# A new order of work in the prologue and the mixer, and a gain row spread over the partitions by TensorE

### What is the reference?

```python
h = x
h = h + 0.5 * rms_norm(swiglu(rms_norm(h, ffn1_norm_pre), ffn1_w1, ffn1_w2), ffn1_norm_post)
h = h + rms_norm(token_mixer(rms_norm(h, mix_norm_pre), w_in, ...), mix_norm_post)
h = h + 0.5 * rms_norm(swiglu(rms_norm(h, ffn2_norm_pre), ffn2_w1, ffn2_w2), ffn2_norm_post)
h = h + rms_norm((p @ w_ple_proj) * sigmoid(rms_norm(h, ple_norm_pre) @ w_ple_gate), ple_norm_post)
```

### What does the change do?

Five things change.

1. The gain of the first norm comes as one row of 4 KB (`gain_row`), first in SP's queue. TensorE multiplies a column of ones by it, in two float32 matmuls of 512 columns, and VectorE's norms read the result, GAIN_0, in PSUM. POOL sets the ones.
2. Prologue: TURNS has another order (S2 ahead of the last S3, S4 last), ScalarE makes norms 4 to 7 in one run, the keeps and remainders follow the new order, POOL makes S4 instead of VectorE, and its sum T4 comes after that. The loads of the convolution's rows go ahead of S1 in POOL's queue.
3. The turn of the convolution's rows goes ahead of P3 of unit 0, and the copy of it into the new part of VectorE's stream that is written out for unit 0: outputs of unit 0, items and sums of unit 1 in another order. `outs_x` is cut in two (`outs_x`, `outs_halves`). ScalarE's stream for unit 0 is written out too.
4. Mixer, VectorE: the split of B_MQ+2 and the remainder of token block 4 go ahead; the scan of the backward rows and the subtraction after it (`gates_dve_back`) go behind the second key convolution; the splits of B_SIG+3 and B_SIG+4 go into the third one.
5. Mixer, others: B_SIG+4 is split by VectorE instead of POOL; POOL waits for the lo parts of the gate rows before it splits B_SIG+5; `sig_pe(4)` goes ahead of the weights on TensorE, and B_SIG+4's hi ahead of the last key head's copy on ScalarE.

```diff
-POOL_LO_SIG = tuple(B_SIG + n for n in (0, 1, 2, 4)) + tuple(range(B_SIG + 5, B_UT + SPLIT, 2))
+POOL_LO_SIG = tuple(B_SIG + n for n in (0, 1, 2)) + tuple(range(B_SIG + 5, B_UT + SPLIT, 2))
...
-    [("A22", 0), ("S1", 0), ("A22", 1), ("S1", 1), ("S3", 0), ("A22", 2), ("S1", 2), ("S3", 1), ("A22", 3), ("S1", 3),
-     ("S3", 2), ("S3", 3)] + [(x, b) for x in ("S2", "S4") for b in range(4)]
+    [("A22", 0), ("S1", 0), ("S3", 0), ("A22", 1), ("S1", 1), ("A22", 2), ("S3", 1), ("A22", 3), ("S1", 2), ("S3", 2),
+     ("S1", 3), ("S2", 0), ("S2", 1), ("S3", 3), ("S2", 2), ("S2", 3)] + [("S4", b) for b in range(4)]
...
+        GAIN_0 = ps[1][:, :]
+
+        def gain_pe(pe):
+            pe.wait_ge(gain_in, 16)
+            pe.wait_ge(eps_ready, 3)
+            for n in range(2):
+                cols = slice(n * HALF, (n + 1) * HALF)
+                mm = nc.tensor.matmul(GAIN_0[:, cols], ones[:, :], gain_row[:, cols], start=True, stop=True)
+            mm.then_inc(rows_turned, 1)
...
@@ start_act @@
             norm(5)
-            keep(8, 9)
+            norm(6)
+            norm(7)
             p1_keep(act, 0)
-            keep(9, 10)
-            norm(6)
-            keep(10, 13)
-            norm(7)
+            keep(8, 15)
             item_hi_act(act, 2)
-            keep(13, 20)
-            item_hi_act(act, 3)
+            keep(15, 18)
...
+            item_hi_act(act, 3)
+            keep(18, 23)
+            item_hi_act(act, 4)
             p5_keep(act, 0)
-            item_hi_act(act, 4)
-            keep(20, 24)
+            keep(23, 26)
+            item_hi_act(act, 5)
             p7_keep(act, 0)
-            item_hi_act(act, 5)
-            keep(24, 28)
+            keep(26, 28)
             item_hi_act(act, 6)
@@ start_dve @@
-                                               in1=gain_0[:, :], op0=ALU.mult, op1=ALU.mult).then_inc(u0_made, 1)
+                                               in1=GAIN_0, op0=ALU.mult, op1=ALU.mult).then_inc(u0_made, 1)
...
-            dve.wait_ge(gain_in, 16)
+            dve.wait_ge(rows_turned, 1)
...
             norm(5)
-            rest(8, 10)
             norm(6)
-            rest(10, 13)
             norm(7)
+            rest(8, 12)
+            s2(0)
+            rest(12, 15)
+            s2(1)
             item_lo_dve(dve, 2)
-            rest(13, 15)
-            s2(0)
-            rest(15, 17)
-            s2(1)
-            rest(17, 20)
+            rest(15, 18)
+            s2(2)
+            rest(18, 19)
             item_lo_dve(dve, 3)
-            s2(2)
             s2(3)
-            rest(20, 24)
+            rest(19, 23)
             item_lo_dve(dve, 4)
-            for b in range(4):
-                s4(b)
-            rest(24, 28)
+            rest(23, 26)
+            item_lo_dve(dve, 5)
+            rest(26, 28)
+            item_lo_dve(dve, 6)
@@ start_pool @@
             unit_sums(pool, nc.gpsimd, 0, SUMS[:3])
+            pool.dma_start(vec_rows[0:KD, :], t["conv_b"].rearrange("a (k p) -> (a k) p", p=P)).then_inc(vecs_in, 16)
+            pool.dma_start(vec_rows[KD:KD * (TAPS + 1), :], t["conv_w"].rearrange("a c (k p) -> (a c k) p", p=P)
+                           ).then_inc(vecs_in, 16)
             for b in range(4):
                 s1(b)
                 s3(b)
-                if b == 1:
-                    unit_sums(pool, nc.gpsimd, 0, SUMS[3:])
+            for b in range(4):
+                s4(b)
+            unit_sums(pool, nc.gpsimd, 0, SUMS[3:])
@@ ffn1_pe @@
+            gain_pe(pe)
             start_turns(pe, 0, 8)
             product_pe(pe, 0, "P1")
             start_turns(pe, 8, 10)
             product_pe(pe, 0, "P2")
-            start_turns(pe, 10, 20)
+            start_turns(pe, 10, 23)
             product_pe(pe, 0, "P5")
-            start_turns(pe, 20, 24)
+            start_turns(pe, 23, 26)
             product_pe(pe, 0, "P7")
-            start_turns(pe, 24, 28)
-            for product in FIRST_ORDER[4:]:
-                product_pe(pe, 0, product)
+            start_turns(pe, 26, 28)
+            product_pe(pe, 0, "P6")
+            product_pe(pe, 0, "P4")
+            pe.wait_ge(vecs_in, 32)
+            pe.wait_ge(ulo0, len(TURNS))
+            nc.tensor.transpose(VEC_ACC, vec_rows[:, :], ident[0:KD * (TAPS + 1), 0:KD * (TAPS + 1)]
+                                ).then_inc(rows_turned, 1)
+            product_pe(pe, 0, "P3")
@@ ffn1_act @@
+            for i in range(4):
+                item_hi_act(act, PRODUCTS + i)
+            p1_keep(act, 1)
+            item_hi_act(act, PRODUCTS + 4)
+            gates_act_unit(act, 0, 0)
+            gates_act_unit(act, 0, 1)
+            item_hi_act(act, PRODUCTS + 5)
+            for u in range(1, UNITS):
...
@@ ffn1_dve @@
+            outs(0)
+            lo(PRODUCTS)
+            outs_x(0)
+            sums(1, SUMS[:1])
+            lo(PRODUCTS + 1)
+            lo(PRODUCTS + 2)
+            dve.wait_ge(rows_turned, 2)
+            nc.vector.tensor_copy(vecs[:, :], VEC_ACC).then_inc(vecs_ready, 1)
+            lo(PRODUCTS + 3)
+            outs_halves(0)
+            outs_last(0)
+            sums(1, SUMS[1:3])
+            lo(PRODUCTS + 4)
+            sums(1, SUMS[3:])
+            lo(PRODUCTS + 5)
+            for u in range(1, UNITS):
...
@@ gpsimd @@
             pool.dma_start(window[:, :], table("window")).then_inc(window_in, 16)
-            for b in POOL_LO_SIG[3:6]:
+            pool.wait_ge(row_dve, ROW_STEPS + 2)
+            for b in POOL_LO_SIG[3:5]:
                 split_lo_pool(pool, b)
             pool.wait_ge(arg_done, VB)
             pool.dma_start(mlstm_gain[:, :], row("mlstm_norm")).then_inc(mgain_in, 16)
-            for b in POOL_LO_SIG[6:]:
+            for b in POOL_LO_SIG[5:]:
@@ sync @@
+            sp.dma_start(gain_row[:, :], t["ffn1_norm_pre"][0:1, :]).then_inc(gain_in, 16)
             load_x(0)
-            sp.dma_start(gain_0[:, :], row("ffn1_norm_pre")).then_inc(gain_in, 16)
             load_x(1)
@@ scalar @@
             gates_parts_act(act)
-            splits(B_SIG + 3)
+            splits(B_SIG + 4)
             keys_left(act, 3)
@@ vector @@
             post_norm(dve, 7)
+            splits(B_MQ + 2)
             mix_add(dve, 6)
             mix_add(dve, 7)
-            splits(B_MQ + 2)
+            mix_rest(dve, 4)
             pre_norm(dve, 6)
             splits(B_MQ + 3)
             pre_norm(dve, 7)
-            mix_rest(dve, 4)
...
             convolve_keys(dve, 1)
+            gates_dve_back(dve)
             splits(B_SIG)
...
-            convolve_keys(dve, 2)
-            splits(B_SIG + 3)
+            convolve_keys(dve, 2, lambda n: splits(B_SIG + 1 + n) if n in (2, 3) else None)
             gates_parts_dve(dve)
@@ tensor @@
-            for m in range(4):
+            for m in range(5):
                 sig_pe(pe, m)
...
-                for m in {4: (4,), 7: (5,), 8: (6, 7)}.get(v, ()):
+                for m in {6: (5,), 8: (6, 7)}.get(v, ()):
```

More of the change, by code:

```diff
@@ L215, in build @@
         junk0 = at("junk0", 132, [P, 2, D], BF16)
-        gain_0 = at("gain_0", 136, [P, D])
+        gain_row = at("gain_row", 136, [1, D])
+        ones = at("ones", 140, [1, P])
         tmp = at("tmp", 128, [P, GROUP, S])
@@ L1023, in ffn1_act @@
         def ffn1_act(act):
-            for u in range(UNITS):
+            for i in range(4):
[6 more added lines that the diff above has]
+            for u in range(1, UNITS):
                 ahead = PRODUCTS * (u + 1)
-                if u:
+                if u > 1:
                     p1_keep(act, u)
-                    item_hi_act(act, PRODUCTS * u + 6)
+                item_hi_act(act, PRODUCTS * u + 6)
                 item_hi_act(act, ahead)
-                if u:
-                    p5_keep(act, u)
+                p5_keep(act, u)
                 for i in range(1, 4):
                     item_hi_act(act, ahead + i)
-                if u:
-                    p7_keep(act, u)
+                p7_keep(act, u)
                 item_hi_act(act, ahead + 4)
@@ L1098, in sums @@
                     unit_sums(dve, nc.vector, u, names)
-            for u in range(UNITS):
+            outs(0)
[14 more added lines that the diff above has]
+            for u in range(1, UNITS):
                 ahead = PRODUCTS * (u + 1)
-                if u == 0:
-                    lo(5)
                 lo(PRODUCTS * u + 6)
                 lo(ahead)
-                if u:
-                    halves(u - 1)
-                else:
-                    dve.wait_ge(vecs_turned, 1)
-                    nc.vector.tensor_copy(vecs[:, :], VEC_ACC).then_inc(vecs_ready, 1)
+                halves(u - 1)
                 sums(u + 1, SUMS[:1])
@@ L1533, in key_silu, with convolve_keys @@
             nc.scalar.activation(keys[:, h, :, :], keys[:, h, :, :], ACT.Silu).then_inc(keys_ready, 1)
-        def convolve_keys(dve, h):
+        def convolve_keys(dve, h, between=lambda n: None):
             dve.wait_ge(key_left, h + 1)
```

(8 more changed lines are left out.)

24 lines of the change are left out of this document (11 added, 13 removed).

### Where does the old version spend its time?

How to read it: one execution, slowest core, us unless ns; L and a number is a source line. 1 busy time by engine, 2 the same in 40 slices (tenths; PEclk the granted TensorE clock), 3 DMA queues, 4 the chain that set the end, 5 groups by cost and what they waited for, 6 DMA issues and landing times.

```text
span 1075.9 us, 13533 instructions; the slowest of 8 cores (1062.8 to 1075.9 us)
## 1 busy us (share of the span) xinstructions
PE 1023.4 (95%) x4781; PEld 844.2 (78%) x4781; DVE 801.9 (75%) x1074; ACT 548.8 (51%) x851; POOL 195.5 (18%) x164
## 2 busy tenths in 40 slices
PE   4889999999999999999999999999989999999987
PEld 3668888888888888887888888888767789778765
DVE  5867667667766766665778888876977936989887
ACT  5643333333333333344444475755464645788776
POOL 2602112202212220220000000036253423000000
PEclk9899999999999999999999999999989999999999
DMA  7024334243333524389887664794145579999992
...
DMA packets 128178, 185.62 MB, mean 173 GB/s; under 512 B 8842, under 2 KB 65216, under 8 KB 128112
## 3 DMA queue, kind: packets, MB, share of 16 engines
...
## 4 chain that ended last, share of the span: by engine, by line
PE 73%; DVE 13%; DMA 6%; ACT 4%; issue 3%; SPq 0%; DVEq 0%; ACTq 0%
PE acc L461 23%; PE acc L463 23%; PE acc L462 23%; DVE w_lo L447 3%; DMA w_raw<-ffn_w 2%; DVE keys L1557 2%; DMA down_raw<-ffn_w 2%; ACT w_hi L443 1%; DVE item_lo L872 1%; PE acc L1714 1%; DMA x_in<-x 1%; PE acc L1708 1%; PE acc L2250 1%; DMA w_raw<-u_dram 1%; PE acc L764 1%
## 5 line engine op out<-in xcount | busy, mean ns | idle before, releaser
L447 DVE TENSOR_TENSOR w_lo<-w_raw,w_hi 128x1024 fp32r<-128x1024 f32 x134 | 172.1, 1307 | 42.1 <-ACT w_hi L443 40.9
L443 ACT ACTIVATE w_hi<-w_raw 128x1024 fp32r<-128x1024 f32 x150 | 156.5, 1057 | 72.3 <-PE acc L463 37.4
L461 PE MATMUL acc<-S_hi,item_hi 128*128 128x512 f32 x352 | 137.6, 391 | 0.2 <-DVE S_lo L689 0.2
L463 PE MATMUL acc<-S_hi,item_lo 128*128 128x512 f32 x352 | 137.2, 390 | 0.0
L462 PE MATMUL acc<-S_lo,item_hi 128*128 128x512 f32 x352 | 137.2, 390 | 0.0
L461 PE MATMUL acc<-item_hi 128*128 128x512 f32 x308 | 121.1, 393 | 2.2 <-DVE item_lo L872 2.2
L463 PE MATMUL acc<-item_hi,item_lo 128*128 128x512 f32 x308 | 120.6, 391 | 0.0
L462 PE MATMUL acc<-item_lo,item_hi 128*128 128x512 f32 x308 | 120.4, 391 | 0.0
L872 DVE TENSOR_TENSOR item_lo<-item_f,item_hi 128x512 fp32r<-128x512 f32 x88 | 75.9, 862 | 59.2 <-ACT item_hi L857 59.2
L461 PE MATMUL acc<-A_hi,item_hi 128*128 128x512 f32 x264 | 104.7, 397 | 5.2 <-ACT p_x L997 3.8
L857 ACT ACTIVATE item_hi<-down_raw 128x512 fp32r<-128x512 f32 x110 | 67.1, 626 | 77.4 <-PE acc L463 63.8
...
## 6 DMA issues: line engine op xcount, KB each, us to landing
w_raw<-ffn_w SPq DMA_DIRECT2D x66, 512.0 KB, 13.9
w_raw<-w_in SPq DMA_DIRECT2D x46, 512.0 KB, 6.1
quarter<-ffn_w SPq DMA_DIRECT2D x88, 256.0 KB, 4.9
down_raw<-ffn_w SPq DMA_DIRECT2D x88, 256.0 KB, 5.5
down_raw<-hid_dram SPq DMA_DIRECT2D x77, 256.0 KB, 4.3
...
hid_dram<-hid_f POOLq DMA_DIRECT2D x11, 512.0 KB, 3.2
x_in<-x SPq DMA_DIRECT2D x8, 512.0 KB, 11.4
```

Source lines behind the costliest of these rows:

```text
L443: nc.scalar.activation(w_hi[:, b % SPLIT, :], w_raw[raw_slot(b)][:, :], ACT.Copy).then_inc(whi_ready, 1)
L447: nc.vector.tensor_tensor(w_lo[:, b % SPLIT, :], w_raw[raw_slot(b)][:, :], w_hi[:, b % SPLIT, :].bitcast(F32), ALU.subtract).then_inc(wlo_ ...
L461: nc.tensor.matmul(acc, a_hi, b_hi, start=first, stop=False, skip_group_check=more)
L463: return nc.tensor.matmul(acc, a_lo, b_hi, start=False, stop=last, skip_group_check=more)
```

### How fast was the old version?

| | |
|---|---|
| timed runs, 3 | 1076.33, 1076.39, 1078.97; median 1076.39 |
| profiled execution | 1077.71; span of its slowest core, core 5: 1075.9 |
| spans of the cores | 1062.8, 1075.0, 1074.1, 1064.2, 1066.0, 1075.9, 1072.6, 1066.0 |
| busy share of the span | TensorE 95%, VectorE 75%, ScalarE 51%, POOL 18% |

### Faster or slower?

Change in run time: -0.94%.

The changed kernel takes 1065.41 us (median of four runs: 1064.58, 1065.01, 1065.81 and 1068.61) where the kernel before, in the runs beside it, took 1076.33, 1076.39 and 1078.97 (a fourth, 1205.18, lies 12% above these and is left out). The medians are 11.0 us apart. The ratio on record is 0.9906, 95% interval 0.9889 to 0.9924: a gain of about 1%, clear of the scatter. The forecast was 1064.7 with a range of 1060.0 to 1070.5, so the total was right. The way there was right in part only: three terms of the sum were off by 1 to 3 us and cancelled, so that the closeness of the total is partly luck.

The account below looks back on a forecast made before the run. The prediction took the kernel as a TensorE stream with holes. Prologue -5.6 and mixer -6.1 gave -11.7 from the profiled 1077.71, so 1066.0; the median lies 1.3 lower, so 1064.7 us, range 1060 to 1070.5.

Parts of the forecast that it names:

- The gain: Prologue: the row is ready at 4.9, hidden by block 0's load; TensorE starts at 8.3 instead of 9.81.
- norm 0 gains 1.5: Prologue: the first norm no longer waits for the row's broadcast and comes 1.5 us earlier.
- To P5 and unit 1: Prologue: P5 starts at 39.3, 2.65 us earlier, and unit 1 at 56.2, 5.6 earlier.
- Rival 2: Prologue: four VectorE operations each wait out a POOL operation, P5 at 42.5, 3.2 us lost, total 1068; chance 0.15.
- What is late next: Unit 1: a new wait of 4.1 us before P3, then 1.35 for half pace; prologue gains 5.6.
- Rival 1: Unit 1: no new wait, the quarter comes quickly and the pace holds, prologue -9, total 1061.3; chance 0.15.
- The projection: Mixer: the 2.28 us wait goes, some of it lost to later splits; 1.8 us stay.
- The parts: Mixer before the weights: gm_r and spread_r cost 2.1 us instead of 6.25; net -2.9 after VectorE's added split.
- rival 4: TensorE drops to half pace after new waits in the prologue and mixer, total up to 1087; chance 0.03.
- From the weights on: Mixer, weights to scores: 11.3 us instead of 13.3, bounded by ScalarE; 1.6 us of the mixer's total gain.
- Rival 3: From 860 us on, loads cannot move and half or all the gain is waited away, 1070.5 to 1076.4; chance 0.1.

Follow-up runs that it names:

- e6: The changed kernel with the learned row again broadcast by a transfer instead of through TensorE: 1129.24 us, 2.6 above the changed kernel beside it.
- e3: The changed kernel with, in unit 1, P5's copy and the products of unit 0's halves ahead of unit 2's first item: 14.8 us below the kernel before.
- e8: The changed kernel with unit 0's halves and P5's copy earlier in unit 1, and gates' remainders 1 and 2 on VectorE: 1119.57 us, ratio to before 0.9893.
- e10: The kernel of e8 run again on another chip: 1106.75 us, 5.7 below the changed kernel on the same chip.
- e11: The changed kernel with the turn of the convolution vectors again behind P3 of unit 0: 13.2 us below the kernel before.
- e2: The mixer's part of the change alone, on the prologue of the kernel before: 1113.44 us, 5.2 faster than before.
- e7: The changed kernel without POOL's wait for the row operations ahead of its two splits: 1125.33 us, 1.3 below the changed kernel beside it.

### Why the prediction came out right, and where it did not

*The gain.* One product of 512 columns is not four turns of 128 columns (0.97) but two records of 0.94, so both took 3.75, near the far end of 3.9, and the row was ready at 6.07 instead of 4.9. It was hidden, as said: block 0's root came at 7.12. The term "norm 0 gains 1.5" was too large (0.5 over the cores). Block 0 landed about 0.9 later than before (its first ScalarE pass starts at 5.65, at 4.71 in the earlier trace rows; 0.75 over the cores), where I had counted one issue, 0.41 to 0.45. P1 lost that as well: 20.29 for 19.4.

*To P5 and unit 1.* 40.31 for 39.3 in core 7; -2.6 for -2.65 over the cores. The norms at 1.28 were cheaper than my 1.45, and the two S2 that met a POOL operation took 1.11 and 1.20 instead of 0.68, together about as priced. Rival 2, POOL holding VectorE through whole operations in the prologue, did not happen; e6 shows that the norms would have been held (2.1 each) with the row still in SBUF. (The 42.5 of that rival leaves out the 0.8 for a turn that the forecast's own sum has; with it, it is 43.3.) Unit 1 starts at 56.2 over the cores (its P1 is copied at 59.1, 2.9 after it starts), as forecast.

*What is late next.* The step that failed is the cause of the new wait before P3 of unit 1, "the item of unit 2's first quarter, whose load waits for T2": the load was in time, and the wait was 2.67, not 4.1, set by ScalarE's table load and gates and by VectorE's order behind them (e3, e8, e10). I had followed VectorE and the loads and not ScalarE's queue. The half pace behind the wait, priced at 1.35 in every core, came in five of eight (granted clock of a stretch below 1.00 between 60 and 80 us; before, in all eight). With 1.4 from the wait this makes -7.4 out of -5.6. Rival 1, no wait at all, was mispriced at -9: by the prediction's own numbers P3 could have started at 64.5 where it had started at 75.54, which is -11.0, and e10, which has almost no such wait, has P1 of unit 2 11.1 earlier than before. So -7.4 is a third of the way to it. The 4.94 in front of the vectors' copy, which I took for the gate of unit 1's start, was only where VectorE stood: e11.

*The projection.* -1.8 forecast; -2.8 in the changed kernel, -2.0 in e2. The mechanism holds: the wait of 2.28, which all eight cores had, is gone in all eight, and TensorE's idle time from the first to the last turn falls from 3.15 to 1.29 in the mean, -1.9. The other 0.9 goes with the clock: before, five of eight cores had a granted clock of 0.97 over this stretch, in the changed kernel one. No run shows that the new order did that.

*The parts.* The pair costs 2.03 instead of 6.25, forecast 2.1, and e7 shows that POOL's wait does this. Mis-sized is the net of the stretch, -2.7 forecast and about 0.1 longer as measured. From 4.22 saved go 1.22 for VectorE's new remainder, which I counted, 2.77 (5.84 - 3.07, in the two cores shown) for POOL's three earlier remainders, which I did not, and 0.6 for TensorE's pace (below). I had read the rule from two rows at the parts and applied it in the prologue, but not to the POOL operations that stood ahead and whose partners the new order changed. The Trainium skill, "SBUF — State Buffer", section "Who interferes with whom", states for any VectorE instruction with two SBUF inputs that it contends with a GpSimd instruction that reads SBUF. The trace agrees: `row_d`, issued at 757.72 while POOL runs to 759.95, ends 1.08 after that, at 761.03, where alone it took 1.21. The 4.63 that TensorE now waits for the fourth block of the gates was to cost nothing, like the 2.05 forecast for it, since the weights wait for VectorE until 778.52. But the products behind it ran at a lower clock (0.66 from 770 to 780 in core 7), which rival 4 had feared, and ended 0.9 after VectorE. In seven of eight cores the weights start 0.3 to 0.9 after VectorE's last operation for them, 0.6 in the mean of all; before it was 0.05 or 0.06 in every core.

*From the weights on.* -1.6 forecast, -1.4 measured. Rival 3 did not come: the last stage is as long as it was.

So -11.7 became -12.3 in the mean span of the eight cores (-11.0 in the medians of the slowest core's time): 1.8 more in the prologue, 0.2 more from there to the projection, 1.0 more in the projection and 0.7 more at the end, against 2.9 less at the parts and 0.2 less to the scores. What the 0.7 at the end comes from stays open.
